# Expert pieces laid differently around the second half's attentions, on VectorE, TensorE and ScalarE

### What is the reference?

```python
def first_block(x, mem, ...):                  # x (1, 512, 1024), float32 throughout
    h = rmsnorm(x, g_norm[0])
    q, k, v, su, sv, pc, gate = split_columns(h @ w_in)
    ya = window_sink_attention(q, k, v, sinks)     # "band": 8 heads, blocks of 128 queries
    yb = spatial_gating(su, sv, g_sgu, w_s, b_s)
    yc = multiscale_pool(pc, w_pool, pool_scale)
    merged = sum(sigmoid(gate_n) * (y_n @ w_branch_n) for n in range(3))
    x = x + rmsnorm(merged @ w_out, ...)
    x = x + rmsnorm(memory_attention(x, mem), ...) # "mem": 4 heads over 256 memory rows
    return x + rmsnorm(square(relu(hf @ w_up)) @ w_down, ...)

def second_block(x, c, ...):
    ...                                            # "mla" and "fox": two causal attentions, 8 heads each
    x = x + gate1 * (concat(o_a, o_b) @ w_o)
    return x + gate2 * _peer(_modulate(x, ...), w_pq, sub_keys, peer_u, peer_v)

def _peer(h, w_pq, sub_keys, peer_u, peer_v):      # per token 8 heads x 16 of 16384 experts
    ...                                            # two top-16 lists per head, then the best 16 pairs
    a = einsum("bcd,bchkd->bchk", h, peer_u[expert])
    return einsum("bchk,bchkd->bcd", gate * gelu(a), peer_v[expert])
```

### What was edited?

In the second half's attentions VectorE emits no expert piece ahead of the first two units, at most one ahead of each of the next three, and at most two ahead of each later one; before the band attention it emits at most one where it emitted all that were due. TensorE's batches stand 12 us behind the model clock between the units instead of 5, and the call after the second scores emits what was due 2 us ago instead of what will be due in 4. ScalarE's pieces inside the attentions stand 8 us later.

```diff
     def __init__(self, work):
         self.work, self.next = work, next(work)

-    def until(self, now):
-        while self.next is not None and self.next <= now:
+    def until(self, now, most=math.inf):
+        while self.next is not None and self.next <= now and most > 0:
             self.next = next(self.work, None)
+            most -= 1
...
             EARLY, LATE, FIRST = 4.0, 5.0, 4.0
-
-            def tick(us):
+            LATE_ATTENDING = 12.0
+
+            def tick(us, late=LATE):
                 clock[0] += us
                 if experts_now[0] is not None:
-                    experts_now[0].until(clock[0] - LATE)
+                    experts_now[0].until(clock[0] - late)
...
-                        if i == 1:
-                            fill()
+                        if i == 1 and experts_now[0] is not None:
+                            experts_now[0].until(clock[0] - 2.0)
...
-                    tick(each)
+                    tick(each, LATE_ATTENDING)
...
+            LAG = dict.fromkeys(("band", "mem", "mla", "fox"), 8.0)
+
             def until(hf, stage, part=0.0):
                 if hf:
-                    experts_now.until(pace.at(hf, stage, part))
+                    experts_now.until(pace.at(hf, stage, part) - LAG.get(stage, 0.0))
...
                 for i in range(n + 5):
-                    until(hf, kind, i / (n + 6))
+                    until(hf, kind, i / (n + 6), 0 if i < 2 else 1 if i < 5 else 2)
...
-            def until(hf, stage, part=0.0):
+            def until(hf, stage, part=0.0, most=math.inf):
                 if hf:
-                    experts_now.until(pace.at(hf, stage, part) - BEHIND.get(stage, 0.0))
+                    experts_now.until(pace.at(hf, stage, part) - BEHIND.get(stage, 0.0), most)
...
-                until(hf, "qkv", 0.9)
+                until(hf, "qkv", 0.9, 1)
```

### What did one profiled run look like?

The page is one execution under the profiler, slowest core; times in us unless marked ns, Lnnn a source line. Parts: engine busy times, 40 slices in busy tenths (PEclk is TensorE's granted clock), DMA queues, the critical chain, the costliest instruction groups (busy, mean ns, idle before and its releaser), DMA issues.

```text
span 2531.4 us, 26631 instructions
## 1 busy us (share of the span) xinstructions
PE 1967.9 (78%) x9392; PEld 1364.1 (54%) x9392; DVE 1336.3 (53%) x2972; ACT 501.6 (20%) x1204; POOL 1080.7 (43%) x1090
## 2 busy tenths in 40 slices
PE   8999999999879979998999999788942333333335
PEld 6888678886557767775787874453720000000001
DVE  4454210002425986657644556865568676767650
ACT  3411332002442232113311022342110000000000
POOL 2010000000001456555555553674477777777764
PEclk9999999998988989999999989899976655666656
DMA  7486334443325989998999998998899999999997
GB/s 279 164 320 243 121 108 150 150 150 106 123 93 200 382 340 363 393 398 327 388 393 385 384 356 309 336 340 329 327 377 411 409 409 410 409 410 409 409 409 309
DMA packets 215014, 780.21 MB, mean 308 GB/s; under 512 B 23923, under 2 KB 26547, under 8 KB 213859
## 3 DMA queue, kind: packets, MB, share of 16 engines
q0 software_dynamic: 155136, 564.97, 57.4%
q1 hardware_dynamic: 57560, 208.49, 22.5%
q10 hardware_dynamic: 2187, 5.05, 0.6%
HBM read 771.83 MB, written 6.58 MB: 307 GB/s over the span
## 4 chain that ended last, share of the span: by engine, by line
PE 59%; DMA 12%; POOL 11%; DVE 7%; issue 7%; ACT 3%; ACTq 0%; SPq 0%; DVEq 0%; POOLq 0%
PE bank L625 46%; POOL main L558 10%; DMA main<-in_peer_v,idx_v 7%; PE bank L889 5%; DMA main<-in_peer_u,idx 3%; PE bank L823 2%; PE bank L841 2%; POOL ring L558 2%; DMA ring<-in_w_stream 1%; DMA ring<-in_peer_u,idx 1%; DVE main L1828 1%; PE bank L832 1%; PE bank L1178 1%; PE bank L707 1%; ACT main L1210 1%
## 5 line engine op out<-in xcount | busy, mean ns | idle before, releaser
L625 PE MATMUL bank<-main,ring 128*128 128x256 f32 x4864 | 1085.2, 384 | 22.0 <-ACT main L1428 5.7
L625 PEld LDWEIGHTS bank<-main,ring 128*128 128x128 f32 x4864 | 926.2, 192 | 181.6 <-issue 35.1
L889 PE MATMUL bank<-main,w_wide 128*32 128x512 f32 x2048 | 358.5, 834 | 412.0 <-DMA main<-in_peer_v,idx_v 386.5
L558 POOL DMA_INDIRECT main<-in_peer_v,idx_v x512 | 514.9, 1006 | 380.1 <-PE bank L889 238.8
L558 POOL DMA_INDIRECT main<-in_peer_u,idx x427 | 447.2, 1047 | 312.4 <-DVE dots L1828 135.9
L889 PEld LDWEIGHTS bank<-main,w_wide 128*32 128x32 f32 x2048 | 71.3, 134 | 635.6 <-issue 634.6
L1828 DVE CUSTOM_DVE_ANT_0 main<-h_a,main 128x1024 f32<-128x1024 f32 x256 | 313.6, 1225 | 107.0 <-DMA main<-in_peer_u,idx 89.6
L1210 ACT ACTIVATE main<-bank 128x256 f32<-128x256 f32 (+4 forms) x336 | 141.8, 437 | 713.7 <-PE bank L625 696.8
L625 PE MATMUL bank<-ring,main 128*128 128x512 f32 (+3 forms) x624 | 245.4, 547 | 17.9 <-DMA ring<-in_w_stream 17.9
L1828 DVE CUSTOM_DVE_ANT_0 main<-bank,main 128x1024 f32<-128x1024 f32 x144 | 176.3, 1225 | 88.3 <-issue 82.2
L625 PEld LDWEIGHTS bank<-ring,main 128*128 128x128 f32 x624 | 110.7, 199 | 124.2 <-issue 108.8
(11 more groups left out here) (255 smaller groups left out, 1513.2 us busy)
## 6 DMA issues: line engine op xcount, KB each, us to landing
ring<-in_w_stream SPq DMA_DIRECT2D x372, 512.0 KB, 6.4
main<-in_w_ada POOLq DMA_DIRECT2D x48, 512.0 KB, 9.4
main<-in_peer_v,idx_v POOLq DMA_INDIRECT x512, 12.0
main<-in_peer_u,idx POOLq DMA_INDIRECT x427, 10.4
main<-in_sub_keys SPq DMA_DIRECT2D x2, 1024.0 KB, 9.5
main<-rows_d SPq DMA_DIRECT2D x1, 1536.0 KB, 10.0
ring<-in_peer_u,idx POOLq DMA_INDIRECT x85, 17.9
main<-in_xT ACTq DMA_DIRECT2D x1, 1024.0 KB, 5.4
```

What stands on the lines that cost most here:

```text
L558: gp.indirect_dma_start(rows_buf[slot], None, table, bass.IndirectOffsetOnAxis(ap=where, axis=0)).then_inc(landed[slot], 16)
L625: ins = pe.matmul(o, lhsT, rhs, **kw)
L889: last = mm(y_bank[half][s * CG:(s + 1) * CG, :], w_wide[:, lo:lo + CG], v_buf[slot][:, half * 512:(half + 1) * 512], start=q == 0, stop=q ...
```

### How fast was the old version?

| | |
|---|---|
| median of 3 runs | 2539.06 us |
| the profiled execution | 2533.26 us, span 2531.4 us |
| busy share of the span | TensorE 78%, VectorE 53%, GpSimd 43%, ScalarE 20% |
| chain that ended last | TensorE 59%, DMA 12%, GpSimd 11%, VectorE 7%, issue 7% |
| TensorE in 40 slices, in tenths | 8999999999879979998999999788942333333335 |
| VectorE in 40 slices, in tenths | 4454210002425986657644556865568676767650 |
| DMA in GB/s, slices 25 to 30 | 309 336 340 329 327 377 |
| DMA in GB/s, slices 31 to 39 | 411 409 409 410 409 410 409 409 409 |

### What was predicted before the run?

The prediction took the second half's dense chain on TensorE to set the time, before a tail of gathers at a steady 409 GB/s. It summed 4 + 7 - 2 = 9 us gained, giving 2530 us, between 2512 and 2548.

### What happened to the run time?

Change in run time: +0.28%.

The change takes 2548.54 us, the median of 42 runs (2538.05 to 2561.82), where the kernel before took 2544.05 us in 42 runs (2525.96 to 2555.4). The ratio to before is 1.0028, with a 95% interval of 1.0015 to 1.0041: slower by some 7 us (the medians alone lie 4.5 us apart), where 9 us less were forecast, and half a microsecond outside the forecast range. The profiled execution took 2549.26 us (span 2547.4 us), close to its median; that of before, 2533.26 us, lies among the quick ones of its runs, so the two traces stand 16 us apart where the kernels are 7 apart.

A forecast was written before the change was run, and what follows sets the result against it.

The forecast's parts named there:

- 4 kept at the band: Band attention's start: TensorE's 8.45 us idle shrinks to about 1 us; six moved pieces return later, so 4 us stay gained.
- 7 in the other attentions: In mla, fox and mem: waits shrink as VectorE's pieces thin out and batches stand later, 7 us gained.
- 2 lost to later batches: Later batches free slots later, GpSimd issues the next gathers later, batches behind fox wait longer: about 2 us lost.
- The 3.43 us in mla: Wait behind VectorE's normalisation in the mla attention, expected to shrink as part of the 7 us.
- The premise: Second half's dense chain: a microsecond out of an attention brings the last experts forward about one, if first-half gathers keep up.
- The way to the other side: Four attentions hold batches 7 us longer; gather-queue slips cost about 20 us in `peer_v` waits behind mla and fox; slower chance 0.13.

### Why was the prediction wrong?

The forecast was 9 us less (4 kept at the band, 7 in the other attentions, 2 lost to later batches); the kernel became 0.28% slower, some 7 us. Of the 18.5 us between the forecast time (2530 us) and the measured one, 5 are the base: the forecast started from 2539.06 us, the median of 3 runs, and 42 runs of the kernel before gave 2544.05.

**The main cause is TensorE's batches standing later.** With them put back, and the caps and ScalarE's lag kept, the kernel took 2533.99 us, 0.998 of before (0.9961 to 0.9998), against 1.0028 (1.0015 to 1.0041) with them late: 0.48%, some 12 us. Without the caps they cost 0.37% (1.0012 of before with the batches as before, 1.0049 with them late). The step that failed is the one that priced a later batch at "about 2 us lost": it cost some 12. What was left to gain was smaller too: with the batches put back, the caps and ScalarE's lag together gained 0.2%, some 5 us, where 4 + 7 were forecast.

**What a later batch costs has two parts.** One is the one that the forecast named: slots of the `peer_v` ring come free later, GpSimd's queue stands (7.76 us towards the end of mem, where with the batches put back the same group of gathers went out without a wait), and a later batch waits. In the dense part those waits add up to 7.7 us before, 12.8 with the change and 9.5 with the batches put back; the new one is 4.42 us behind mem. It returned in every kernel whose batches stood late in mem (4.42, 4.53, 4.30 us) and in none of the others (at most 0.47). The other part the forecast put at nothing, without a reason: TensorE's clock. While the units' short products wait for ScalarE again and again in the band's first half, the granted clock falls to the lower of its two levels, 1.2 GHz, at about 921 us. With the batches put back one of them stood at 925.15 us, and behind it a unit's scores took 0.70 us again; with the change the first batch came at 938.06, and the scores took 1.17 us until 937. In the same 15 us of the band the mean granted clock was 0.52 of 2.4 GHz with the change and 0.54 with the batches late in the band alone, against 0.77 in both kernels whose band had its batches as before. From the band's first scores to mem's first scores the same 1200 matmuls are busy 238.82 us with the change and 231.66 us with the batches put back. The Trainium skill, "TensorE: Matmul & The Clock Gate", Part 1 (The HAM clock gate), puts it as "the default state is throttled, and activity releases the throttle"; these rows of the band agree, with 0.77 where the batch stood and 0.52 where it was moved out, but in fox two traces differ from it, and what they measured decides: there 25 us of work without a pause stayed at 0.50 (last section).

**How much falls to each is not settled by the run times.** Late in the band alone gave 0.9997 of before, late in mem, mla and fox alone 0.9993, with intervals of 0.3% either way. By the traces the band's share is mostly clock (6.6 us longer, 4.1 of them busy time of the same matmuls), and mem's is the wait, with the batch behind it at the lower clock (3.64 us with the change, 1.92 with the batches put back). What ScalarE's lag does under the late batches was not measured; alone it gave 1.0012 of before (0.9986 to 1.0038).

**The band's gain was right in its mechanism and too small in its size.** The 8.45 us idle at its start went to 0.84, since VectorE has one expert piece there and not seven. The forecast let 4 of the 8 us be kept. With the batches put back the stretch from the band to mem takes 248.13 us against 254.62 before, so 6.5 are kept; of the six pieces that moved into the units, little came back on TensorE's path. With the late batches it is 257.17 us, and all of that gain is gone.

**The 7 us from mem, mla and fox did not come.** The 3.43 us in mla fell to 1.58, but through the batch's new place and not through the thinner pieces: with the caps kept and the batches put back it is 3.43 again. At fox the wait for gathers moved and did not shrink: 4.31 us inside it and 2.42 behind it before, 2.82 ahead of it and 4.65 behind it with the change, 6.7 us and 7.5 in sum.

**The premise held.** Every microsecond of the dense part moves the end: the dense part from the band to the routing's last transposes grew from 933.8 to 949.9 us, the span from 2531.4 to 2547.4, and the tail behind it stayed at 684 us.

**The way to the other side was named, and given too little weight.** The forecast told that slips of the gather queue could bring 20 us of waits back against the 9, for about 2550 us, and gave 0.13 to a kernel slower by over 0.5%. The direction was that, but that 2548.54 us lies so near to 2550 is luck in part: the base stood 5 us higher, and the waits grew by about 5 us in the profile (7.7 to 12.8) and not by 20; the lower clock, which that story did not have, came on top.

### What carries over to other kernels?

A change that thins one engine's work ahead of a start and one that moves another engine's work later are two changes: here the first gains 0.2 to 0.3% (the 0.2 inside the noise) and the second loses 0.4 to 0.5%, and only putting each back alone shows it. Work laid between the units of a thin attention is not only in the way: it frees buffers that a queue in order waits for, and in the band here the clock came back some 9 us sooner with it. Before work is moved later, look at who waits for what it frees, and at the granted clock of the stretch that it leaves.

### What did the runs show that was not expected?

The stretch from the end of mla to the end of fox differs between kernels by its clock far more than by its program. The kernel before, the one with ScalarE's lag alone, and the one with the batches late in the band alone have the same TensorE order there; the windows of these three, in this order:

```profile
1663.01:1719.85 56.84, 49.13 (x326) 31.82 (x326) 37.84 (x80) 25.47 (x62) 40.96 (x37) 0.94 0.94 350
```

```profile
1658.04:1728.98 70.94, 63.99 (x327) 41.77 (x327) 37.84 (x80) 27.04 (x64) 38.32 (x37) 0.74 0.77 277
```

```profile
1655.44:1734.34 78.90, 72.40 (x326) 46.70 (x327) 37.84 (x81) 27.04 (x64) 38.77 (x38) 0.65 0.71 256
```

The same work takes 56.84, 70.94 and 78.90 us, at a mean granted clock of 0.94, 0.74 and 0.65, and GpSimd's rate of gathers falls with it, from 350 to 256 GB/s. ScalarE's lag by itself is not the reason: with the lag and the caps kept and the batches put back, the stretch took 60.25 us at 0.92. In the two slow ones the lower clock held on while TensorE had no idle time at all, until a batch; with the lag alone, then with the batches late in the band alone:

```profile
1673.38:1698.75 25.37, 25.37 (x86) 18.69 (x83) 11.43 (x26) 8.45 (x25) 12.49 (x13) 0.50 0.86 316
```

```profile
1670.40:1696.00 25.60, 25.60 (x87) 18.82 (x90) 12.66 (x28) 8.75 (x26) 13.29 (x13) 0.50 0.87 315
```

In the kernel before, after a wait of about the same length at the same place, a unit's scores took 0.81 us from 1679.47 on, about 1 us behind the batch that had waited; in the slow ones the same scores took 1.59. Why the lower clock held on in two traces and not in the others stays open. It is up to 22 us, most of the spread of before's runs (2525.96 to 2555.4), and three times what the change did. Over the 26 and the 23 runs of before that were taken beside the experiments, a longer time goes with a lower mean clock (correlation -0.63 and -0.73). A single pair of profiles can't price this stretch.
